# Squares ahead of a key split, scores split by group, root and second peer queries moved

## The chip, the cores and the metric

The kernel runs on all 8 cores of one Trainium2 chip. Each core computes 64 of the 512 tokens and reads the same weights; there is no communication between cores. The metric is device time in microseconds of the slowest core.

## The reference

A decoder layer on 512 tokens of width 1024, in float32: an RMS norm, projections, sparse (compressed, selected, windowed) and sliding-window attention, a residual, then a PEER feed-forward layer and a last norm. The PEER layer picks 16 experts out of 16384 for each token and each of 8 heads:

```python
q = (h @ wq).reshape(B, T, PEER_HEADS, 2, PEER_DKEY // 2)
s = jnp.einsum('bthcd,hcnd->bthcn', q, keys)
s1, i1 = lax.top_k(s[..., 0, :], 16);  s2, i2 = lax.top_k(s[..., 1, :], 16)
...
cs, ci = lax.top_k(cand, PEER_TOPK);  gate = jax.nn.softmax(cs, axis=-1)
act = jax.nn.gelu(einsum('cd,ced->ce', h, u[eidx]))
out = einsum('ce,ced->cd', gate * act, v[eidx])
```

Here h is the residual after the second norm, and u and v are tables of 16384 rows of 1024 numbers.

## The kernel before

Each engine has its own program, written out by hand, and the engines meet through semaphores (S["name"]); an engine executes strictly in the order written. The work has these stages.

**Projections.** x arrives transposed in 8 chunks. ScalarE rounds each to a high part (x_hi, L777), VectorE makes the low part (x_lo, L1250), and TensorE (PE) multiplies high and low parts in three passes. Five key and value matrices are treated alike: KC and VC in halves during the load (L382 to L388), then KS, KW and KSW: split_k (ScalarE, L740) makes the high part of the matrix, split_low (VectorE, L1038) its low part, project_k (PE, L370 to L374) multiplies. Between KS and KW, PE adds up the sum of squares of x (L487), for which ScalarE squares 8 chunks into two buffers (square, L746) and VectorE adds them (L1264). The result sets the norm factor.

**Attention.** The 64 tokens of a core are two waves of 32, and each wave takes 3 steps (s) of 2 groups, twelve half steps n in all. For each: scores(s) on PE (L424), shift(n) on VectorE (L1075), exponentials(n) on ScalarE (L752), scale(n) on VectorE (reciprocal of the sum and a multiply, L1089 to L1097), turn(n) on PE (a transpose, L433), keep_turned(n) on ScalarE (L765), weigh(s) on PE (L452). project_out (L471) makes the output, add_residual (L1322) the residual of a wave.

**Routing.** Wave and half of the heads give four rounds. turn_h (L605), peer_queries(wave, i) (L619; waits for two quarters of wq), keep_queries and turn_queries (L843, L628), peer_scores (L636); then route_first on VectorE finds the best pair (MAX8, L1175), gives the first expert (best_found, L1184) and the first eight (routed, L1154), and route_second the other eight. root on GpSimd (L933) makes the norm factor of h, which the gate exponentials (L861) use.

**Experts.** 64 tiles, n = 0 to 63: each is one expert for each of 128 (token, head) pairs. GpSimd gathers 128 rows of u and v (8 KB each, 1 MiB a tile, L996) into one of 9 slots; VectorE makes the dot product (dot, L1225), ScalarE its gelu (L869), VectorE the weight (L1237), ScalarE spreads it over a diagonal (L874), PE sums (mix, L665). Tiles 0 to 3 go into slots 4 to 7, tiles 4 to 7 into the same slots again, so gather(4 + j) waits for mix(j): slots 0 to 3 still hold the output weights (wo), slot 8 the turned probabilities. From tile 8 on all nine are used in turn. The last four tiles are gathered in halves. Work of the second wave stands between the tiles, by conditions on n. ScalarE uses tables of functions: Exp and Gelu are in different ones, and a load (ACT_TABLE_LOAD) stands where the function changes; copies need none.

SyncE issues the weight loads in a fixed order, some behind semaphores: w_out waits for the values (v_made), the first two quarters of wq for q_made, the last two for hid_made. GpSimd issues one small gather (first_got) ahead of gather 0.

## Time and profile before

| what | us |
|---|---|
| median of the three timed runs | 311.18 (310.69 to 311.66) |
| profiled execution | 311.95 |
| its span, slowest core (core 5) | 310.1 |
| spans of the eight cores | 305.6 to 310.1 |
| busy: PE, VectorE, ScalarE, GpSimd | 185.2, 183.6, 106.6, 104.9 |
| moved by DMA | 96.92 MB, mean 313 GB/s |
| first and second quarter of wq issued, core 5 | 60.8, 61.2 |
| the same, core 0 | 62.05, 62.5 |

A window row gives, for a stretch of the span: its length, the busy time of each engine with the number of instructions, the TensorE clock granted (1.00 is full speed), the busy share of the core's 16 DMA engines and what they moved in GB/s. Timeline rows give start, duration, engine, line and operation, tiles, and in brackets how long the engine was idle before and what released it. In the page, PE is TensorE, DVE VectorE, ACT ScalarE, POOL GpSimd. All times are from the start of a core's span.

### The profile page before, as it was taken

How to read it: one execution, taken by the hardware profiler on the slowest of the kernel's cores; microseconds unless marked ns; L12 is line 12 of the kernel's file. 1: busy time of each engine (PE TensorE's matmuls, PEld its weight loads, DVE VectorE, ACT ScalarE, POOL GpSimd, SP SyncE). 2: the span in 40 equal slices, each digit the busy share in tenths (PEclk: the TensorE clock that was granted, in tenths of full speed). 3: DMA queues.
4: the chain of work that ended last, by engine and by line, in shares of the span. 5: the costliest groups of instructions: out<-in, count | busy, mean ns of one | idle time of the engine just before them, and what ended most of it. 6: DMA issues, size and time to landing. Idle time of an engine off the chain costs nothing.

```text
span 310.1 us, 4344 instructions; the slowest of 8 cores (305.6 to 310.1 us)
## 1 busy us (share of the span) xinstructions
PE 185.2 (60%) x1528; PEld 94.4 (30%) x1528; DVE 183.6 (59%) x530; ACT 106.6 (34%) x263; POOL 104.9 (34%) x99
## 2 busy tenths in 40 slices
PE   7798999999998682823870565044433333332414
PEld 7686899355545440401320111010100000000001
DVE  2657661548369945688369877985444534545550
ACT  3648163349424531211251332036212234211232
POOL 0020004324046057321241586145563443437000
PEclk9799899999999998765765555555555555555555
DMA  6999999999995999999999999999999999999980
...
DMA packets 15461, 96.92 MB, mean 313 GB/s; under 512 B 1728, under 2 KB 2256, under 8 KB 6608
## 3 DMA queue, kind: packets, MB, share of 16 engines
...
q8 instruction: 12, 0.20, 0.2%
q14 instruction: 9, 0.07, 0.1%
HBM read 96.38 MB, written 0.26 MB: 312 GB/s over the span
## 4 chain that ended last, share of the span: by engine, by line
PE 32%; DMA 31%; DVE 21%; ACT 6%; issue 5%; POOL 2%; POOLq 1%; SPq 0%; DVEq 0%; ACTq 0%
DMA wo<-in_uv,expert 20%; DMA wo<-in_uv,tail 6%; PE ps L619 4%; PE ps L665 4%; DVE v_rows L1225 3%; DMA v_rows<-in_uv,expert 3%; DVE wo L1225 3%; PE ps L516 2%; PE ps L509 2%; DMA r<-in_xT 2%; PE ps L424 2%; ACT act_out L869 2%; DVE r L1264 2%; PE ps L382 1%; PE ps L409 1%
## 5 line engine op out<-in xcount | busy, mean ns | idle before, releaser
L665 PE MATMUL ps<-v_rows,rstd_b 128*32 128x256 f32 x304 | 37.7, 584 | 59.9 <-ACT rstd_b L874 53.4
L996 POOL DMA_INDIRECT v_rows<-in_uv,expert x36 | 43.7, 1213 | 59.7 <-PE ps L665 44.7
L1225 DVE CUSTOM_DVE_ANT_0 v_rows<-v_rows,r 128x1024 f32<-128x1024 f32 x38 | 46.5, 1224 | 24.0 <-DMA v_rows<-in_uv,expert 24.0
L869 ACT ACTIVATE act_out<-act_in,stat 128x1 f32<-128x1 f32 x64 | 18.9, 295 | 115.0 <-DVE act_in L1225 114.9
L665 PE MATMUL ps<-wo,rstd_b 128*32 128x256 f32 x208 | 27.1, 612 | 50.5 <-ACT rstd_b L874 50.1
L996 POOL DMA_INDIRECT wo<-in_uv,expert x24 | 31.0, 1292 | 37.9 <-PE ps L665 35.1
L1225 DVE CUSTOM_DVE_ANT_0 wo<-wo,r 128x1024 f32<-128x1024 f32 x26 | 31.9, 1227 | 16.5 <-DMA wo<-in_uv,expert 15.2
L665 PEld LDWEIGHTS ps<-v_rows,rstd_b 128*32 128x32 f32 x304 | 7.6, 134 | 87.3 <-ACT rstd_b L874 79.5
L1237 DVE SCALAR_TENSOR_TENSOR wgt<-act_out,rgsum,gate 128x1 f32<-128x1 f32 x64 | 14.0, 219 | 30.4 <-ACT act_out L869 30.3
L874 ACT ACTIVATE rstd_b<-own,wgt 128x32 f32<-128x32 f32 x64 | 20.6, 321 | 21.1 <-DVE wgt L1237 21.1
L665 PEld LDWEIGHTS ps<-wo,rstd_b 128*32 128x32 f32 x208 | 5.2, 136 | 71.9 <-ACT rstd_b L874 68.4
L619 PE MATMUL ps<-r 128*32 128x256 f32 x256 | 16.4, 414 | 0.0
L619 PEld LDWEIGHTS ps<-r 128*32 128x32 f32 x256 | 8.7, 120 | 7.7 <-issue 2.6
L752 ACT ACTIVATE r<-r,nmin 128x512 f32<-128x512 f32 (+1 forms) x12 | 7.7, 644 | 8.9 <-DVE nmin L1075 8.9
L409 PE MATMUL ps<-v_hi,x_hi 128*128 128x256 f32 (+2 forms) x32 | 9.9, 310 | 0.0
L410 PE MATMUL ps<-v_lo,x_hi 128*128 128x256 f32 (+2 forms) x32 | 9.5, 298 | 0.0
L411 PE MATMUL ps<-v_hi,x_lo 128*128 128x256 f32 (+2 forms) x32 | 9.5, 297 | 0.0
L963 POOL TENSOR_TENSOR r<-r,small 128x1024 f32<-128x1024 f32 x2 | 3.8, 1898 | 15.9 <-ACT r L295 15.9
L471 PE MATMUL ps<-wo,x_own 128*32 128x256 f32 x128 | 8.3, 383 | 0.0
L373 PE MATMUL ps<-x_lo,k_hi 128*128 128x512 f32 (+1 forms) x24 | 8.2, 354 | 0.0
L374 PE MATMUL ps<-x_hi,k_lo 128*128 128x512 f32 (+1 forms) x24 | 8.2, 354 | 0.0
L1250 DVE SCALAR_TENSOR_TENSOR x_lo<-r,k_raw,x_hi 128x512 fp32r<-128x512 f32 x8 | 6.6, 846 | 2.6 <-ACT x_hi L777 2.5
...
## 6 DMA issues: line engine op xcount, KB each, us to landing
r<-in_wq SPq DMA_DIRECT2D x4, 2048.0 KB, 22.4
r<-in_w_q SPq DMA_DIRECT2D x8, 512.0 KB, 17.2
r<-in_w SPq DMA_DIRECT2D x2, 2048.0 KB, 15.6
wo<-in_w_out SPq DMA_DIRECT2D x1, 4096.0 KB, 17.6
...
k_raw<-in_w_k SPq DMA_DIRECT2D x2, 512.0 KB, 12.7
...
```

The lines of the kernel that those rows point to most:

```text
L373: pe.matmul(dst, k_hi[:, n % 2, k, :], x_lo[:, k, cols], start=False, stop=False)
L409: pe.matmul(dst, x_hi[:, k, ts], v_hi[:, k, 0:width], start=(k == 0), stop=False)
L410: pe.matmul(dst, x_hi[:, k, ts], v_lo[:, k, 0:width], start=False, stop=False)
L411: mm = pe.matmul(dst, x_lo[:, k, ts], v_hi[:, k, 0:width], start=False, stop=(k == KD - 1))
L471: mm = pe.matmul(ps[c * WT:(c + 1) * WT, OUT_BANK, 0:QUARTER], oT[:, b, wave_tokens(wave)], wo[:, b, c * QUARTER:(c + 1) * QUARTER], start ...
L619: mm = pe.matmul(ps[hh * WT:(hh + 1) * WT, PQ_BANK[wave], 0:256], hT[:, b, c * WT:(c + 1) * WT], wq[2 * i + hh // 2][:, 2 * c + b, hh % 2 ...
L665: mm = pe.matmul(ps[c * WT:(c + 1) * WT, MIX_BANK[wave], 0:QUARTER], spread[:, n % 4, :], v_part(n)[:, c * QUARTER:(c + 1) * QUARTER], sta ...
L869: act.activation(act_out[:, n:n + 1], act_in[:, n:n + 1], ACT.Gelu_apprx_tanh, scale=stat[:, col:col + 1]).then_inc(S["geluded"], 1)
L874: act.activation(spread[:, n % 4, :], diag, ACT.Copy, scale=wgt[:, n:n + 1]).then_inc(S["spread_set"], 1)
L996: pool.indirect_dma_start(rows, None, table, bass.IndirectOffsetOnAxis(ap=at, axis=0)).then_inc(got, 16)
L1225: dve.tensor_tensor_reduce(u_part(n), u_part(n), h_reps[n // (TILES // 2)], 1.0, 0.0, ALU.mult, ALU.add, act_in[:, n:n + 1]).then_inc(S["d ...
L1237: dve.scalar_tensor_tensor(out=wgt[:, cols], in0=act_out[:, cols], scalar=rgsum[:, i:i + 1], in1=gate[:, i, s:s + BATCH], op0=ALU.mult, op ...
```

## The change

Nothing of the arithmetic changes; instructions change places, and a few waits with them.

- ScalarE squares chunks 0 to 3 ahead of the cast of KS, and VectorE adds their three sums ahead of the low part of KS. VectorE's small negation for the sinks (nsink) and its wait for `own` move behind the diagonal.
- scores(4) and scores(5) are issued group by group: the first group of step 4 ahead of turn_h(0), the second behind it; the first group of step 5 ahead of peer_scores(0, 0), the second behind it. The wait for the keys moves there too.
- GpSimd makes the root of h behind gather 0 instead of ahead of the small first gather.
- VectorE runs finish_h(0) and route_first(0) ahead of scale(8) and scale(9), and scale(10) ahead of dot(0).
- peer_queries(0, 1), turn_queries(0, 1) and peer_scores(0, 1), with their copies on ScalarE, move behind tiles 4, 5 and 6. The query results of the four rounds get PSUM banks 0, 7, 2, 2.
- turn(10) moves ahead of start_mix(0) on PE, keep_turned(10) ahead of tile(0) on ScalarE.

```diff
@@ -266,7 +266,7 @@
...
     H_SUM_BANK, HT_BANK, H_REP_BANKS = (1, 7), (4, 5), ((0, 4), (1, 7))
-    PQ_BANK, PQT_BANK, PS_BANK = (0, 2), (4, 5), (3, 4, 6, 3)
+    PQ_BANK, PQT_BANK, PS_BANK = (0, 7, 2, 2), (4, 5), (3, 4, 6, 3)
     MIX_BANK, F_SUM_BANK = (0, 1), 2
@@ -411,16 +411,16 @@
-            def scores(s):
+            def scores(s, groups=(0, 1)):
                 wave, kind, width = pair_of(s)
-                if s >= 1:
-                    pe.wait_ge(S["shifted"], 2 * s)
                 if s == 3:
...
                 kT = (ksT, kwT, kswT)[kind]
-                for g in range(2):
+                for g in groups:
                     rows = slice(g * HD, (g + 1) * HD)
+                    if s >= 1:
+                        pe.wait_ge(S["shifted"], 2 * s - 1 + g)
                     pe.matmul(scores_ps(g)[:, 0:width], qT[rows, wave, kind // 2, :], kT[rows, 0:width],
@@ -613,10 +613,11 @@
...
                     pe.wait_ge(S["h_spread"], 2)
+                    pe.wait_ge(S["shifted"], STEPS)
                 for b in range(2):
...
                         for hh in range(4):
-                            mm = pe.matmul(ps[hh * WT:(hh + 1) * WT, PQ_BANK[wave], 0:256], hT[:, b, c * WT:(c + 1) * WT],
+                            mm = pe.matmul(ps[hh * WT:(hh + 1) * WT, PQ_BANK[2 * wave + i], 0:256], hT[:, b, c * WT:(c + 1) * WT],
                                            wq[2 * i + hh // 2][:, 2 * c + b, hh % 2 * 256:hh % 2 * 256 + 256],
@@ -653,8 +654,7 @@
             def start_mix(wave):
-                if wave:
-                    pe.wait_ge(S["h_spread"], 4)
+                pe.wait_ge(S["h_spread"], 2 * wave + 2)
                 pe.matmul(ps[:, MIX_BANK[wave], 0:QUARTER], ident, h2[:, wave, :], start=True, stop=False)
@@ -671,27 +671,26 @@
+            scores(4, (0,))
             turn_h(0)
-            pe.wait_ge(keys_in, 16)
-            scores(4)
+            scores(4, (1,))
             peer_queries(0, 0)
...
             turn_queries(0, 0)
-            scores(5)
+            scores(5, (0,))
+            pe.wait_ge(keys_in, 16)
             peer_scores(0, 0)
+            scores(5, (1,))
             send_h(0)
...
             weigh(3)
-            peer_queries(0, 1)
             turn(8)
             turn(9)
-            turn_queries(0, 1)
-            peer_scores(0, 1)
             weigh(4)
+            turn(10)
             start_mix(0)
-            turn(10)
             for n in range(TILES):
@@ -710,10 +709,14 @@
...
                     project_out(1, 3)
+                if n == 4:
+                    peer_queries(0, 1)
                 if n == 5:
                     turn_h(1)
+                    turn_queries(0, 1)
                 if n == 6:
                     peer_queries(1, 0)
+                    peer_scores(0, 1)
                 if n == 7:
@@ -778,8 +781,10 @@
...
                     act.copy(k_hi[:, VC, halves[0]], k_raw[RAW_SLOT[VC]][:, halves[0]]).then_inc(S["vc_high"], 1)
+            for k in range(KD // 2):
+                square(k)
             split_k(KS)
-            for k in range(KD):
+            for k in range(KD // 2, KD):
                 square(k)
@@ -840,7 +845,7 @@
...
                     act.wait_ge(S["pq_turned"], at)
-                act.copy(q_rows, ps[:, PQ_BANK[at // 2], 0:256]).then_inc(S["pq_kept"], 1)
+                act.copy(q_rows, ps[:, PQ_BANK[at], 0:256]).then_inc(S["pq_kept"], 1)
@@ -890,19 +895,21 @@
...
             exponentials(11)
-            keep_queries(1)
             keep_turned(8)
             keep_turned(9)
-            keep_queries_turned(1)
+            keep_turned(10)
             for n in range(TILES):
...
                 if n == 0:
-                    keep_turned(10)
                     keep_turned(11)
...
                     keep_out(act, 1, NSA_PS[1], 0)
+                if n == 5:
+                    keep_queries(1)
+                if n == 6:
+                    keep_queries_turned(1)
                 if n == 7:
@@ -990,7 +997,6 @@
             scale_h(0)
-            root(S["h_mean"], H_COL[0] + 1, S["h_rstd"])
@@ -1010,6 +1016,8 @@
...
             for n in range(TILES - SPLIT):
+                if n == 1:
+                    root(S["h_mean"], H_COL[0] + 1, S["h_rstd"])
                 if n == 1 or (n and n % (TOPK // 2) == 0):
@@ -1254,15 +1262,18 @@
...
                                       ALU.subtract).then_inc(S["vc_low"], 1)
-            dve.wait_ge(own_in, 16)
-            own_step.add(dve.tensor_scalar(nsink[:, :], sink, -1.0, None, ALU.mult))
+
+            def add_squares(first, end):
+                for k in range(first, end):
+                    dve.wait_ge(S["squared"], k + 1)
+                    if k > 1:
+                        dve.wait_ge(S["squares_added"], k - 1)
+                    dve.tensor_tensor(square_sum, squares[:, 0, :] if k == 1 else square_sum, squares[:, k % 2, :],
+                                      ALU.add).then_inc(S["squares_added"], 1)
+
+            add_squares(1, KD // 2)
             split_low(KS)
-            for k in range(1, KD):
-                dve.wait_ge(S["squared"], k + 1)
-                if k > 1:
-                    dve.wait_ge(S["squares_added"], k - 1)
-                dve.tensor_tensor(square_sum, squares[:, 0, :] if k == 1 else square_sum, squares[:, k % 2, :],
-                                  ALU.add).then_inc(S["squares_added"], 1)
+            add_squares(KD // 2, KD)
             split_low(KW)
@@ -1273,6 +1284,8 @@
...
                               rstd[:, :].unsqueeze(2).to_broadcast([P, TT, P]), ALU.mult).then_inc(S["diagonal"], 1)
+            dve.wait_ge(own_in, 16)
+            own_step.add(dve.tensor_scalar(nsink[:, :], sink, -1.0, None, ALU.mult))
             for h in range(2):
@@ -1363,20 +1376,19 @@
...
             scale(7)
+            finish_h(0)
+            route_first(0)
             scale(8)
             scale(9)
-            finish_h(0)
-            route_first(0)
             shift(10)
...
             route_second(0)
+            scale(10)
             dve.wait_ge(S["h_spread"], 2)
...
                 dot(n)
-                if n == 0:
-                    scale(10)
                 if n == 5:
...
                     square_h(1)
```

On PE, behind the output projection of the first wave (L471): turning the residual (L605), scores (L424), peer queries (L619, after L620), sum of h (L644), turned queries (L628), peer scores (L636), spreading h (L652). Before:

```order
L605 MATMUL ps<-small,own 128x128 x2
L424 MATMUL ps<-ksT,qT 128x512 x2
L619 MATMUL ps<-r 32x256 x32
L644 MATMUL ps<-stat,own 128x1
L628 MATMUL ps<-small,q_rows 128x128 x2
L424 MATMUL ps<-kwT,qT 128x512 x2
L636 MATMUL ps<-keys,q_peer 32x128 x8
L652 MATMUL ps<-r,own 128x512 x2
```

After:

```order
L424 MATMUL ps<-ksT,qT 128x512
L605 MATMUL ps<-small,own 128x128 x2
L424 MATMUL ps<-ksT,qT 128x512
L620 MATMUL ps<-r 32x256 x32
L645 MATMUL ps<-stat,own 128x1
L629 MATMUL ps<-small,q_rows 128x128 x2
L424 MATMUL ps<-kwT,qT 128x512
L637 MATMUL ps<-keys,q_peer 32x128 x8
L424 MATMUL ps<-kwT,qT 128x512
L653 MATMUL ps<-r,own 128x512 x2
```

One scores matmul of each pair has gone ahead of the turned residual, and one behind the peer scores.

On ScalarE, from the spreading of h (L854, after L859) to the spread weight of tile 0 (L874, after L879): copies of turned probabilities (L765, after L768), exponentials (L752, after L755), copies of the second peer queries (L843, L849), gate exponentials (L861, after L866), gelu (L869, after L874). Before:

```order
L854 COPY r<-ps 128x512 [waits s_h_sent] x2
L765 COPY v_rows<-ps 128x256 [waits s_weighed,s_p_turned] x2
L752 ACTIVATE r,sums<-r,nmin 128x512 [waits s_shifted] x2
L843 COPY q_rows<-ps 128x256 [waits s_pq_turned,s_pq_made]
L765 COPY v_rows<-ps 128x512 [waits s_weighed,s_p_turned] x2
L849 COPY q_peer<-ps 128x256 [waits s_s_made,s_pq_turned]
L861 ACTIVATE gate,gsum<-gate,stat 128x16 [waits s_h_rstd,s_gated]
L869 ACT_TABLE_LOAD
L869 ACTIVATE act_out<-act_in,stat 128x1 [waits s_dotted]
L874 ACTIVATE rstd_b<-own,wgt 128x32 [waits s_weights_set]
```

After:

```order
L859 COPY r<-ps 128x512 [waits s_h_sent] x2
L768 COPY v_rows<-ps 128x256 [waits s_weighed,s_p_turned] x2
L755 ACTIVATE r,sums<-r,nmin 128x512 [waits s_shifted] x2
L768 COPY v_rows<-ps 128x512 [waits s_weighed,s_p_turned] x3
L866 ACTIVATE gate,gsum<-gate,stat 128x16 [waits s_h_rstd,s_gated]
L874 ACT_TABLE_LOAD
L874 ACTIVATE act_out<-act_in,stat 128x1 [waits s_dotted]
L879 ACTIVATE rstd_b<-own,wgt 128x32 [waits s_weights_set]
```

A third copy of turned probabilities, that of half step 10, now stands ahead of the gate exponentials and of the table load; the two copies of the second peer queries are gone from here.

On VectorE, from the end of the first routing (L1154, after L1162) to the first part of the second (L1200, after L1208): scale (L1089 to L1097, after L1097 to L1105) and shift (L1075, after L1083). Before:

```order
L1154 SCALAR_TENSOR_TENSOR expert<-picked 128x7 [waits s_dve_own]
L1075 ISA r,nmin<-t_n,ps 128x512 [waits s_p_turned,s_scored,s_t_n_set]
L1075 ISA nmin 128x1
L1075 ISA r,nmin<-t_n,ps 128x512 [waits s_p_turned,s_scored,s_t_n_set]
L1075 ISA nmin 128x1
L1200 MATCH_REPLACE r<-top,ps 128x128 [waits s_dve_own]
```

After:

```order
L1162 SCALAR_TENSOR_TENSOR expert<-picked 128x7 [waits s_dve_own]
L1097 TENSOR_SCALAR rsum<-sums 128x1 [waits s_expd]
L1099 RECIPROCAL rsum<-rsum 128x1 [waits s_dve_own]
L1105 TENSOR_SCALAR r<-r,rsum,gsig 128x512 [waits s_dve_own]
L1097 TENSOR_SCALAR rsum<-sums 128x1 [waits s_expd]
L1099 RECIPROCAL rsum<-rsum 128x1 [waits s_dve_own]
L1105 TENSOR_SCALAR r<-r,rsum,gsig 128x512 [waits s_dve_own]
L1083 ISA r,nmin<-t_n,ps 128x512 [waits s_p_turned,s_scored,s_t_n_set]
L1083 ISA nmin 128x1
L1083 ISA r,nmin<-t_n,ps 128x512 [waits s_p_turned,s_scored,s_t_n_set]
L1083 ISA nmin 128x1
```

Two scales now stand between the first routing and the shifts.

## Rows read from the trace of the kernel before

**Rows 1.** Spans and mean granted clock of two cores, from the view by core.
```profile
core 0: 309.8 us, clock 0.715
...
core 5: 310.1 us, clock 0.705
```

**Rows 2.** Stretches of core 5: engines busy, clock, DMA share, GB/s.
```profile
54.50:56.00 1.50, 1.50 (x10) 0.55 (x8) 1.12 (x2) 1.33 (x8) 0.00 (x0) 1.00 0.26 109
...
95.50:98.00 2.50, 1.73 (x32) 1.13 (x36) 2.33 (x10) 0.98 (x4) 1.52 (x2) 1.00 0.07 9
98.00:111.50 13.50, 10.53 (x149) 6.58 (x145) 11.55 (x47) 7.59 (x20) 3.89 (x5) 1.00 0.98 309
...
240.00:300.00 60.00, 19.21 (x144) 3.40 (x136) 29.97 (x63) 15.28 (x44) 21.73 (x17) 0.50 0.98 332
```

**Rows 3.** Timeline of GpSimd in core 5, gathers 0 and 4.
```profile
95.37 0.95 POOL L996 DMA_INDIRECT v_rows<-in_uv,expert  x1 [1.11 <-DVE expert L1184]
...
107.95 1.45 POOL L996 DMA_INDIRECT v_rows<-in_uv,expert  x1 [7.23 <-PE ps L665]
```

**Rows 4.** Core 0: gather 4 in its timeline, and a stretch.
```profile
109.20 1.45 POOL L996 DMA_INDIRECT v_rows<-in_uv,expert  x1 [7.20 <-PE ps L665]
...
99.00:112.00 13.00, 10.85 (x140) 6.39 (x132) 10.84 (x45) 7.46 (x19) 3.84 (x4) 1.00 0.95 318
```

**Rows 5.** Timeline of PE in core 5, key matrices and the sum of squares.
```profile
21.75 1.98 PE L370 MATMUL ps<-x_hi,k_hi 128*128 128x512 f32 x8
...
28.85 1.23 PE L487 MATMUL ps<-ones,r 128*128 128x1 f32 x8 [1.50 <-DVE r L1264]
29.94 3.46 PE L370 MATMUL ps<-x_hi,k_hi 128*128 128x512 f32 x8
```

**Rows 6.** ScalarE's cast of KS, and the landing of KW issued at 15.07.
```profile
20.42 1.05 ACT L740 CAST k_hi<-t_n 128x1024 fp32r<-128x1024 f32 x1 [2.96 <-PE ps L388]
...
k_raw<-in_w_k SPq DMA_DIRECT2D x1, 512.0 KB, 12.2
```

**Rows 7.** PE around the first peer queries; landings of wq's first and first two quarters.
```profile
85.84 1.13 PE L424 MATMUL ps<-ksT,qT 64*128 64x512 f32 x4
86.90 3.66 PE L619 MATMUL ps<-r 128*32 128x256 f32 x64
...
r<-in_wq SPq DMA_DIRECT2D x1, 2048.0 KB, 17.6
...
r<-in_wq SPq DMA_DIRECT2D x2, 2048.0 KB, 21.1
```

**Rows 8.** Core 0: start of the peer queries, landing of wq's second quarter.
```profile
88.14 1.07 PE L619 MATMUL ps<-r 128*32 128x256 f32 x16
...
r<-in_wq SPq DMA_DIRECT2D x1, 2048.0 KB, 23.9
```

**Rows 9.** Timeline of VectorE in core 5, first routing to scale(10).
```profile
93.20 0.49 DVE L1175 MAX8 top<-ps 128x8 f32<-128x128 f32 x2 [1.06 <-PE ps L636]
...
104.20 1.23 DVE L1225 CUSTOM_DVE_ANT_0 v_rows<-v_rows,r 128x1024 f32<-128x1024 f32 x1
...
105.73 0.55 DVE L1097 TENSOR_SCALAR r<-r,rsum,gsig 128x512 f32<-128x512 f32 x1
```

**Rows 10.** Timeline of ScalarE in core 5, gate exponentials to tile 1.
```profile
102.36 0.33 ACT L861 ACTIVATE gate<-gate,stat 128x16 f32<-128x16 f32 x1
...
102.80 1.28 ACT L869 ACT_TABLE_LOAD   x1
...
106.64 0.32 ACT L874 ACTIVATE rstd_b<-own,wgt 128x32 f32<-128x32 f32 x1 [0.88 <-DVE wgt L1237]
107.02 0.59 ACT L765 COPY v_rows<-ps 128x512 f32<-128x512 f32 x1
...
108.75 0.30 ACT L869 ACTIVATE act_out<-act_in,stat 128x1 f32<-128x1 f32 x1
109.34 0.32 ACT L874 ACTIVATE rstd_b<-own,wgt 128x32 f32<-128x32 f32 x1 [0.29 <-DVE wgt L1237]
```

## The prediction, made before the changed kernel was run

> **What bounds the kernel now.** I read the spans of the cores first [rows 1]. Core 5 is the slowest, 310.1 us, and core 0 ends 0.3 us before it. The profiled execution took 311.95 us, so 1.85 us lie outside the span; the median of the three timed runs is 311.18 us. The sums below are made on spans, and their difference is put on the median.
>
> Next come the stretches of core 5 with their DMA share [rows 2]. From 240 to 300 us the 16 DMA engines are busy 98% of the time and move 332 GB/s, while PE works 19 of 60 us and VectorE 30. So the long gather stage is set by bytes: 60 full gathers of 1 MiB and the last four experts in halves. From there on nothing an engine does faster shortens the run, and what counts is when this stream starts and whether it ever runs dry. It runs dry at two places: 54.5 to 56 us (share 0.26) and 95.5 to 98 us (share 0.07). The second is the gap between the last weight matrix and the first gather. The change aims at this gap: it lets gather 0 be issued sooner.
>
> Then the first gathers on GpSimd [rows 3]. Gather 0 is issued at 95.37; the stream shows bytes again at about 98.2, so an issue is followed by its first bytes after some 2.8 us. Gathers 0 to 3 fill slots 4 to 7, and gather 4 needs slot 4 back: it waits until the four matmuls of mix(0) (L665) are done, and starts at 107.95 after 7.23 us of idling. Four gathers are 4.19 MB; the stretch 98 to 111.5 moves 309 GB/s x 13.5 us = 4.17 MB [rows 2]. So their data ends at about 111.6, and gather 4, with bytes from 107.95 + 2.8 = 110.75 on, joins a stream still flowing, 0.85 us in hand. In core 0 gather 4 is issued at 109.20, with bytes from 112.0, and 318 GB/s over the 13 us up to 112 are 4.13 MB [rows 4]: its first four gathers end at about 112.1, so there the margin is nothing. **The gather stream has a second gate, mix(0), only 0 to 0.9 us behind the first.** An earlier gather 0 is worth only as much as mix(0) follows it.
>
> **The squares (first part).** PE is idle 1.5 us ahead of L487, waiting for the last sum of squares, and the eight matmuls of the next key matrix then take 3.46 us, where the same eight took 1.98 us at 21.75: 1.48 us lost at the lower of the two clock levels (1.2 instead of 2.4 GHz), which the rows before and after that wait show [rows 5]. ScalarE idles 2.96 us ahead of its cast at L740 [rows 6]. Four squares fill that idle time. Two of them wait for VectorE's first sum, so I expect the cast about 0.4 us later and PE's third key matrix at most 0.1 to 0.3 us later. All squares are then done by about 25 us instead of 27.7, and L487 starts right behind the third matrix, at 27.3. The fourth key matrix is issued after 15.07 and lands 12.2 us later, 27.4 [rows 6]; its cast takes 1.03 us, so PE starts it at 28.5 instead of 29.94: 1.44 us. If the clock stays up, 1.48 us more, less 0.3 us in which PE would wait for the low half of the fifth matrix: 2.6 us in all. I carry this gain on to the residual at 85 us, because PE is the engine of nearly every link of the chain of waits up to there. The moved nsink is one small instruction on VectorE, ahead of a wait for PE that hides it.
>
> **The chain to gather 0.** The scores of both groups of a step take 1.13 us, so one group costs about 0.53 once the overlap is off [rows 7]. One group goes into PE's wait for the residual, another behind the peer scores: 0.53 + 0.53 us. PE alone would bring the routing forward by 2.6 + 1.06 = 3.7 us (2.5 if the clock still falls). But peer_queries(0,0) starts at 86.90 and needs the second quarter of wq. The first is issued at 60.8 and lands after 17.6 us; the first two have a mean of 21.1 [rows 7], so the second, issued 0.4 us later, takes 24.6 and lands at 85.8. It can come earlier only by what the stream gains at the 54.5 to 56 us gap, at most 1.1 us (1.5 us x 0.74), and nothing if the slowest of the 16 engines had no gap. Middle: 0.55. So in core 5 the routing advances a = 1.1 + 0.55 + 0.53 = 2.2 us (bounds 1.6 and 3.7). In core 0, whose rows all stand 1.25 us later, the second quarter lands 23.9 us after 62.5, at 86.4, against a start at 88.14 [rows 8]: a = 1.7 + 0.55 + 0.53 = 2.8 us. Gather 0 gains another 0.5 us, since the probe gather (L996, first_got) and the root no longer stand right ahead of it; the root, one small instruction, now sits in GpSimd's wait ahead of gather 1 for the first routing. The weights' bytes end 0 to 1.1 us earlier, so the gap at 95.5 shrinks from 2.8 to about 1 us or nothing.
>
> **The chain to mix(0).** Here the change adds work, all of it ahead of slot 4's release. Before, from the first MAX8 (93.20) to the first dot (104.20) VectorE takes 11.0 us, then 3.75 us pass to gather 4: 14.75 us. Now scale(8) and scale(9) come after the first routing, where they used to fill VectorE's wait for the peer scores, and scale(10) comes ahead of dot(0); each is the 0.85 us from the dot's end (104.20 + 1.23 = 105.43) to scale(10)'s end (105.73 + 0.55 = 106.28) [rows 9]. So scale(10) ends 11.0 + 2.55 = 13.55 us after MAX8. PE turns it, and ScalarE copies it, 107.02 - 106.28 = 0.74 us later [rows 10]. Before, ScalarE made this copy after gelu(0); now keep_turned(10) stands ahead of the gate exponentials and of the load of gelu's table, which used to be hidden: exponential at 102.36, load from 102.80 to 104.08, gelu not to be asked for until the dot's end at 105.43. So behind the copy (0.59, 0.5 without the overlap) come 0.44 for the exponential, 1.28 for the table load, 0.59 from gelu to the spread (108.75 to 109.34), and 107.95 - 106.64 = 1.31 from the spread to gather 4. Sum: 13.55 + 0.74 + 0.5 + 0.44 + 1.28 + 0.59 + 1.31 = 18.4 us, which is **3.6 us more than 14.75**. Gather 4 thus moves by 3.6 - a: +1.4 us in core 5 (109.4), +0.8 in core 0 (110.0).
>
> The row of the table load shows 1.28 us and nothing behind it [rows 10]. The Trainium skill (ScalarE: Activation LUTs, What ACT_TABLE_LOAD costs) puts a drain of about 1.38 us beside it. By that rule the sum would be 1.4 us larger; and the time between load and gelu in the kernel before (104.08 to 105.43) can't tell the two apart.
>
> **The sum.** The stream's restart at gather 4 goes from 111.6 to 109.4 + 2.8 = 112.2 in core 5 (+0.6) and from 112.1 to 110.0 + 2.8 = 112.8 in core 0 (+0.7). The idle time of the DMA engines does not vanish: it moves from 95 to 98 us to about 109 to 112. Behind it, gathers 5 to 7 keep their distance (mix(1) shifts as mix(0) does), and from gather 8 on a backlog of several gathers hides the rest: peer_queries(0,1), 3.66 us, now lies in PE's wait between mix(4) and mix(5), and peer_scores(0,1) is needed only for gather 16. That cover is 3 or more gathers deep, about 10 us; were it gone, each would cost its length. Spans: core 5 310.7, core 0 309.8 + 0.7 = 310.5. That is +0.6 us on the span, 311.18 + 0.6 = **311.8 us**.
>
> **Rivals.** (1) The gap closes and nothing takes its place, because the stream doesn't wait for mix(0): 2.8 us of gap and 0.55 of earlier weights, 311.18 - 3.35 = 307.8. For it: the 7% share of rows 2. Against it: 3.6 us of added chain and a margin under 1 us. It would need gather 4 issued by about 105.5, some 4 us earlier than the sum above has it. (2) A moderate gain: the second wq quarter lands the full 1.1 us earlier, or its engines are served in another order, the clock stays up, and a reaches 3.7; then gather 4 moves by -0.1 us and core 5 wins what it has in hand, 0.95 us: 310.2, if core 0 does as well. (3) Slower: wq's second quarter lands no earlier, a = 1.6 in core 5, gather 4 moves by +2.0 us, of which 0.85 is in hand: +1.15 us in core 5; with the clock falling as before, core 0 has a = 2.5 and +1.1 or more: 312.3 to 313. This mechanism, the mix(0) chain, decides when a stays below 2.3 us. (4) Slower by what the table load hid: up to 105.43 - 104.08 = 1.35 us could have passed behind it unseen; on the path that gives 311.8 + 1.35 = 313.2. The page's rule on the drain, above, would be this case. (5) The change doesn't do what it says: PE still waits at the fourth matrix for its bytes; the chain work remains, a loses 1.4, and it ends as (3).
>
> **The numbers.** A measurement of this kernel can tell about 0.3%, 0.93 us, from no change. Forecast (310.3 to 312.1) 0.47; (1) 0.07, (2) 0.13, (3) with (5) 0.29, (4) 0.04. So faster 0.20, same 0.47, slower 0.33. The range leaves out the far gain and the largest losses: 309.8 to 313.2.
>
> **What would show it.** Right: L487 without a wait at 27.3; MAX8 at about 91; gather 0 at about 92.5; in ScalarE's rows copy, exponential, table load and gelu in one run without idling; mix(0) at 108.5 or later; a dip in the DMA share at 109 to 112. Wrong if gather 4 is issued before 107.5, or if that dip is missing.

## The result and the profile after

The changed kernel takes 317.81 us in the median (best 315.02) beside 311.83 us for the kernel before: ratio 1.0194, 95% interval 1.015 to 1.0239. It is **slower by 1.9%, 6 us**, where 311.8 us was forecast and 313.2 was the upper end. Some executions of either kernel have cores at a disturbed clock; ratios and mean spans leave those out. The kernels are also compared by their **mean core span**, over all cores and executions: 307.2 us before (in the first comparison with the experiments), 312.0 after, so +4.8 us; it averages over more than the slowest core does. The rest of the 6 us is that the cores lie further apart: the slowest stands 3.3 us above the mean of its execution, in the kernel before 2.0 to 2.8. For the experiments, **d** is the difference of this mean to that of the kernel before in the same comparison (306.6 to 307.8).

The profiled execution took 317.43 us. Its cores take 308.6 to 315.6 us; core 3 is the slowest and is read below:

```profile
core 3: 315.6 us, clock 0.700
```

**The front of the kernel did what was expected.** PE in core 3, third and fourth key matrix (it answers to [rows 5]):

```profile
22.21 2.11 PE L370 MATMUL ps<-x_hi,k_hi 128*128 128x512 f32 x8
...
27.79 0.95 PE L487 MATMUL ps<-ones,r 128*128 128x1 f32 x8
28.59 2.11 PE L370 MATMUL ps<-x_hi,k_hi 128*128 128x512 f32 x8
```

The first eight matmuls of the fourth matrix take 2.11 us instead of 3.46, because the wait ahead of L487 is gone and the clock stays at 1.00 (2.4 GHz). The cores start the third matrix at different times (19.7 to 23.2 us), so later rows are compared by their distance from that start (KS). VectorE, the first routing, core 3 after (answers to [rows 9]):

```profile
90.94 0.50 DVE L1183 MAX8 top<-ps 128x8 f32<-128x128 f32 x2 [2.12 <-PE ps L637]
```

90.94 - 22.21 = 68.73 us behind KS, where it was 93.20 - 21.75 = 71.45 [rows 5, 9]: 2.72 us gained (2.0 to 2.9 over the cores). Then GpSimd in core 3, gathers 0 and 1 with the root between them, and gathers 4 and 5 (answer to [rows 3]):

```profile
93.11 0.94 POOL L1002 DMA_INDIRECT v_rows<-in_uv,expert  x1 [5.54 <-DVE expert L1192]
94.12 0.57 POOL L940 TENSOR_TENSOR stat<-stat,half 128x1 f32<-128x1 f32 x1
95.06 0.98 POOL L1002 DMA_INDIRECT v_rows<-in_uv,expert  x1 [0.38 <-DVE expert L1162]
...
110.27 1.00 POOL L1002 DMA_INDIRECT v_rows<-in_uv,expert  x1 [11.79 <-PE ps L665]
115.59 1.56 POOL L1002 DMA_INDIRECT v_rows<-in_uv,expert  x1 [4.33 <-PE ps L665]
```

Gather 0 comes 2.7 us earlier after KS (in cores 1, 4 and 6 only 2.0 to 2.2). But from gather 0 to gather 4 it is now 17.16 us instead of 12.58 [rows 3], and **from gather 4 to gather 5 5.32 us**, where it was 111.24 - 107.95 = 3.29. The kernel before, GpSimd, gather 5:

```profile
111.24 0.95 POOL L996 DMA_INDIRECT v_rows<-in_uv,expert  x1 [1.84 <-PE ps L665]
```

ScalarE in core 3 shows the chain that the prediction described (answers to [rows 10]):

```profile
105.65 0.58 ACT L768 COPY v_rows<-ps 128x512 f32<-128x512 f32 x1 [6.08 <-PE ps L433]
106.13 0.31 ACT L866 ACTIVATE gate<-gate,stat 128x16 f32<-128x16 f32 x1
...
106.55 1.28 ACT L874 ACT_TABLE_LOAD   x1
107.85 0.29 ACT L874 ACTIVATE act_out<-act_in,stat 128x1 f32<-128x1 f32 x1
```

Copy, exponential, table load and gelu run without idling. What it did not describe is PE there:

```profile
99.62 1.09 PE L452 MATMUL ps<-v_rows,vals 128*64 128x128 f32 x16 [2.45 <-ACT v_rows L768]
104.50 1.12 PE L433 MATMUL ps<-small,r 128*128 128x128 f32 x4 [3.78 <-DVE r L1105]
105.41 1.06 PE L658 MATMUL ps<-own,small 128*128 128x256 f32 x2
108.88 1.08 PE L665 MATMUL ps<-v_rows,rstd_b 128*32 128x256 f32 x8 [2.41 <-ACT rstd_b L879]
109.89 1.12 PE L433 MATMUL ps<-small,r 128*128 128x128 f32 x4
111.68 1.97 PE L452 MATMUL ps<-v_rows,vals 128*64 128x128 f32 x16 [0.67 <-ACT v_rows L768]
113.59 0.69 PE L460 MATMUL ps<-r,vc 32*64 32x128 f32 x4
114.21 1.08 PE L665 MATMUL ps<-v_rows,rstd_b 128*32 128x256 f32 x8
```

It waits 2.45 and 3.78 us where the second peer queries used to stand and 2.41 us ahead of mix(0), and from turn(10) on everything takes nearly twice its time. Stretches of core 3 (columns as in [rows 2]: the last three are granted clock, DMA share, GB/s):

```profile
99.00:101.00 2.00, 1.09 (x16) 0.85 (x16) 1.90 (x12) 0.57 (x2) 0.00 (x0) 1.00 0.95 258
101.60:118.00 16.40, 10.41 (x74) 5.79 (x78) 10.06 (x30) 5.44 (x15) 2.55 (x2) 0.50 0.61 205
109.00:112.00 3.00, 2.33 (x16) 1.11 (x18) 1.60 (x5) 0.78 (x2) 1.00 (x1) 0.50 0.03 11
116.00:118.50 2.50, 2.50 (x32) 1.21 (x28) 1.78 (x6) 0.91 (x3) 1.15 (x1) 0.54 0.03 7
```

The clock is 0.50 (1.2 GHz) from 101.6 to 118 us; before, it was 1.00 throughout 98 to 111.5 [rows 2]. The stream runs dry twice, at 109 to 112 us and again at 116 to 118.5. Wider stretches, core 5 before and then core 3 after:

```profile
86.00:100.00 14.00, 13.03 (x168) 6.82 (x172) 11.53 (x54) 5.51 (x14) 7.40 (x10) 1.00 0.76 271
107.00:121.00 14.00, 8.51 (x128) 4.53 (x128) 7.00 (x14) 3.97 (x12) 8.00 (x8) 1.00 0.99 317
150.00:200.00 50.00, 23.67 (x220) 6.91 (x220) 38.40 (x141) 13.78 (x39) 22.83 (x19) 0.56 0.99 326
```

```profile
86.00:100.00 14.00, 10.39 (x99) 5.41 (x92) 10.20 (x53) 5.34 (x14) 5.65 (x7) 1.00 0.79 256
107.00:121.00 14.00, 11.44 (x124) 6.20 (x128) 6.44 (x16) 4.73 (x14) 3.89 (x4) 0.60 0.51 186
150.00:200.00 50.00, 29.13 (x240) 8.44 (x240) 35.91 (x118) 16.38 (x46) 23.47 (x20) 0.56 0.93 317
```

Length times (1 - share) is the time in which the DMA engines stood still, by the mean of the 16. The first gap is about as long as before: 3.4 us, now 2.9. From 107 to 121 us it was 0.1 and is **6.9 us**. From 150 to 200 us it was 0.5 and is 3.5; this third dry spell, near 183 us, is there in cores 1, 2, 3 and 6 (2 to 4.5 us), not in cores 0, 4, 5 and 7.

The traces show how a delay gets there. GpSimd idles 10.2 us ahead of gather 25 in both kernels, until the mix of tile 16 frees its slot. Core 5 before, and core 3 after:

```profile
173.89 1.90 POOL L996 DMA_INDIRECT v_rows<-in_uv,expert  x1 [10.23 <-PE ps L665]
```

```profile
132.14 0.42 DVE L1339 TENSOR_TENSOR r<-ps,small 128x256 f32<-128x256 f32 x1 [4.38 <-PE ps L605]
...
180.63 1.90 POOL L1002 DMA_INDIRECT v_rows<-in_uv,expert  x1 [10.24 <-PE ps L665]
```

Gather 25 comes 158.4 us behind KS instead of 152.1, and gather 16, which waits for the experts of the second routing, 121.1 instead of 114.8. One new wait lies ahead of it: VectorE needs the turned residual of the second wave (L605), which stands behind the late second peer queries on PE, and idles 4.38 us. In cores 0 and 1 this wait is 3.1 and 5.2 us, in the kernel before there is none over 0.6 us. In cores 2 and 6 VectorE waits 3.1 us for the sum of h of the second wave (L645) instead, which stands behind still more of PE's work; before, that wait was at most 1.9 us. The four cores with the dry spell are those whose gather 25 comes latest, 157.9 to 160.3 us behind KS; in the other four it is 154.0 to 155.8.

### The profile page after: what moved, and what is told of

It is laid out like the page before. It is cut to its first block, busy times and chain, and to the rows that moved or that the text cites. A ratio compares the mean times of both kernels' runs of the same rounds, so it can differ in the third digit from the quotient of the medians.

```text
span 315.6 us, 4345 instructions; the slowest of 8 cores (308.6 to 315.6 us)
## 1 busy us (share of the span) xinstructions
PE 192.0 (61%) x1528; PEld 96.1 (30%) x1528; DVE 182.3 (58%) x530; ACT 106.0 (34%) x263; POOL 105.3 (33%) x99
## 4 chain that ended last, share of the span: by engine, by line
PE 40%; DMA 28%; DVE 17%; ACT 6%; issue 5%; POOL 2%; SPq 0%; POOLq 0%; DVEq 0%; ACTq 0%
DMA wo<-in_uv,expert 19%; DMA wo<-in_uv,tail 7%; PE ps L620 6%; PE ps L665 5%; PE ps L471 3%; DVE v_rows L1233 3%; PE ps L424 2%; PE ps L516 2%; DVE wo L1233 2%; PE ps L509 2%; DMA r<-in_xT 2%; PE ps L653 2%; ACT act_out L874 2%; PE ps L370 2%; PE ps L382 2%
## 5 line engine op out<-in xcount | busy, mean ns | idle before, releaser
L1002 POOL DMA_INDIRECT v_rows<-in_uv,expert x36 | 44.5, 1236 | 71.6 <-PE ps L665 53.5
L874 ACT ACTIVATE act_out<-act_in,stat 128x1 f32<-128x1 f32 x64 | 18.9, 295 | 106.5 <-DVE act_in L1233 106.5
L1233 DVE CUSTOM_DVE_ANT_0 wo<-wo,r 128x1024 f32<-128x1024 f32 x26 | 31.8, 1223 | 15.1 <-DMA wo<-in_uv,expert 14.9
L879 ACT ACTIVATE rstd_b<-own,wgt 128x32 f32<-128x32 f32 x64 | 20.6, 321 | 20.9 <-DVE wgt L1245 20.1
L620 PE MATMUL ps<-r 128*32 128x256 f32 x256 | 19.1, 395 | 1.9 <-issue 1.2
L620 PEld LDWEIGHTS ps<-r 128*32 128x32 f32 x256 | 8.8, 113 | 11.4 <-issue 6.0
L755 ACT ACTIVATE r<-r,nmin 128x512 f32<-128x512 f32 (+1 forms) x12 | 7.7, 646 | 9.1 <-DVE nmin L1083 9.1
L433 PE MATMUL ps<-small,r 128*128 128x128 f32 x40 | 7.6, 316 | 4.0 <-DVE r L1105 4.0
L471 PE MATMUL ps<-wo,x_own 128*32 128x256 f32 x128 | 9.6, 430 | 0.0
L768 ACT COPY v_rows<-ps 128x512 f32<-128x512 f32 (+1 forms) x12 | 5.8, 508 | 10.0 <-PE ps L433 10.0
L452 PE MATMUL ps<-v_rows,vals 128*64 128x128 f32 x80 | 6.6, 310 | 3.9 <-ACT v_rows L768 3.9
```

The lines of the kernel that those rows point to most:

```text
L471: mm = pe.matmul(ps[c * WT:(c + 1) * WT, OUT_BANK, 0:QUARTER], oT[:, b, wave_tokens(wave)], wo[:, b, c * QUARTER:(c + 1) * QUARTER], start ...
L620: mm = pe.matmul(ps[hh * WT:(hh + 1) * WT, PQ_BANK[2 * wave + i], 0:256], hT[:, b, c * WT:(c + 1) * WT], wq[2 * i + hh // 2][:, 2 * c + b, ...
L755: act.activation(p, p, ACT.Exp, bias=nmin[:, n:n + 1], scale=-1.0, accum_out=sums[:, n:n + 1]).then_inc(S["expd"], 1)
L874: act.activation(act_out[:, n:n + 1], act_in[:, n:n + 1], ACT.Gelu_apprx_tanh, scale=stat[:, col:col + 1]).then_inc(S["geluded"], 1)
L879: act.activation(spread[:, n % 4, :], diag, ACT.Copy, scale=wgt[:, n:n + 1]).then_inc(S["spread_set"], 1)
L1002: pool.indirect_dma_start(rows, None, table, bass.IndirectOffsetOnAxis(ap=at, axis=0)).then_inc(got, 16)
```

## Experiments

Each run is given with d and with two distances, from gather 0 to 4 and from 4 to 5. The kernel before has 12.6 (12.58 to 12.68 over the cores) and 3.3 us, the changed kernel d = +4.8, 17.2 and 5.3 us in every core.

**One part back at a time.** First the second peer queries, with their turning, scores and copies, back ahead of turn(8):

```diff
             weigh(3)
+            peer_queries(0, 1)
             turn(8)
             turn(9)
+            turn_queries(0, 1)
+            peer_scores(0, 1)
             weigh(4)
```

> The changed kernel with the second peer queries (0,1), their turning and their scores back in their old place, ahead of turn(8) and turn(9); everything else of the change stays. Theory A (two causes: the added work ahead of mix(0), and PE's clock, which fell at 101.6 us in core 3 because PE idled 2.45 and 3.78 us where the queries used to be, so that weigh(5) took 1.97 us instead of 1.09 and the output projection 2.79 instead of 1.5): PE stays at full clock up to mix(3), gather 4 comes 16.4 us after gather 0 instead of 17.16, gather 5 3.3 us after gather 4 instead of 5.32; about 2.5 to 3 us of the 6 come back, ratio to the kernel before 1.008 to 1.012. Rival B (the added work ahead of mix(0) is the whole loss, and the queries' place doesn't matter): ratio stays at 1.019.

Measured: 1.0122 (1.0082 to 1.0163), d = +3.6; distances 16.2 to 16.7 and 4.8 to 5.3. The ratio is near theory A's, but d gives back 1.2 us only, and the mechanism isn't theory A's, since the clock did not stay up: PE, core 3 of this run, still waits 2.83 us ahead of mix(0) and then runs weigh(5) at half speed:

```profile
106.80 0.64 PE L664 MATMUL ps<-v_rows,rstd_b 128*32 128x256 f32 x8 [2.83 <-ACT rstd_b L877]
...
108.70 1.97 PE L452 MATMUL ps<-v_rows,vals 128*64 128x128 f32 x16 [0.68 <-ACT v_rows L766]
```

So with the queries in their old place the wait ahead of mix(0), which the added chain makes, is enough to lower the clock.

Then scale(10), turn(10) and keep_turned(10) back as well:

```diff
             weigh(4)
-            turn(10)
             start_mix(0)
+            turn(10)
...
                 if n == 0:
+                    keep_turned(10)
                     keep_turned(11)
```

> As e1_pq_back, and scale(10), turn(10) and keep_turned(10) are back in their old places too (behind dot(0), behind start_mix(0), behind tile(0)). What stays: squares, split scores, root behind gather 0, first routing ahead of scale(8) and scale(9). Theory A: gelu's table load is hidden again, only 1.7 us of scales stay ahead of mix(0): gather 4 comes 14.3 us after gather 0 (12.58 in the kernel before, 17.16 in the changed one), gather 5 3.3 us behind it; the front gains 2.8 us, so mix(0) ends 0.5 to 1 us earlier than before the change: ratio 0.996 to 1.000. Rival C (a later cause, behind tile 8, holds part of the loss): ratio stays above 1.005.

Measured: 311.66 us in one execution, d = +0.2; distances, over the six cores that the means count, 14.2 to 14.7 in five and 15.4 in one, and 3.3 to 3.7 in four and 5.3 in two. This is close to theory A. The scale(10) group is the largest single part: 3.6 - 0.2 = 3.4 us. That holds most of the fallen clock too, as the second distance shows.

Then the scores unsplit, with scale(8) and scale(9) still behind the routing:

> Squares and root as in the run of those two alone, and scale(8) and scale(9) behind the first routing; scores unsplit. The mean span of undisturbed cores was 1.8 us longer with this and the split scores than without. Theory A (the order of VectorE costs most of it): gather 0 to gather 4 is 14.2 to 15 us as there, ratio 0.998 to 1.002. Theory B (the split scores cost it): gather 0 to gather 4 is 12.6 to 13.9, ratio 0.994 to 0.997.

Measured: 0.9969 (0.9919 to 1.002), d = -0.6; gather 0 to 4 14.2 to 14.3 us in all but one core (15.9). Theory A by the distance; the ratio is at the upper end of theory B's range, and its interval covers both.

And the scales ahead of it again, which leaves squares and root alone:

```diff
+            scale(8)
+            scale(9)
             finish_h(0)
             route_first(0)
-            scale(8)
-            scale(9)
```

> The kernel before with only two parts of the change: four squares ahead of the third key matrix's split, and the root of h behind gather 0. Scores as whole pairs, first routing behind scale(8) and scale(9), peer queries in the old place. Theory A: the front gains 3.15 us, gather 0 is issued 3.6 us earlier and mix(0) follows by 3.1 us, so the stream neither runs dry nor waits: 3 us faster, ratio 0.990. If the split scores had brought 0.5 us each as the prediction had it, this kernel would issue gather 0 about 1 us later than the changed one; if splitting costs (each half takes as long as the pair: 1.12 us in the changed kernel), it issues it 0.4 us earlier.

Measured: 309.80 and 310.16 us, d = -1.6, about half of the 3 us that theory A had. Gather 0 stands 70.3 us behind KS, against 70.8 in four cores of the changed kernel (70.9 in core 3), so splitting the scores costs 0.4 us there. Since two executions give no interval, the same kernel ran again:

> The kernel before with the squares and the root alone moved, again, for an interval: the first time two runs gave 309.80 and 310.16 beside 311.4. Theory A (gather 0 comes 3.3 us earlier after the third key matrix, but mix(0) waits for the second peer queries, which wait 0.9 to 3.4 us for the third quarter of wq): ratio 0.993 to 0.997, mean span about 305.6 beside 307.2. Theory B (a chance of two runs): 0.999 to 1.001.

Measured: **0.9927 (0.9902 to 0.9952)**, 308.82 us, d = -2.1, slightly better than theory A; distances 12.6 in five cores, 13.7, 15.0 and 16.3 in the others, and 3.3. Gather 0 gains 3.3 us (70.34 behind KS, 73.62 before). This gain shrinks at gather 4 because in some cores the second peer queries, still ahead of mix(0) on PE, start late. PE in core 7 of the first of these runs:

```profile
92.09 0.66 PE L452 MATMUL ps<-v_rows,vals 128*64 128x128 f32 x8 [0.79 <-ACT v_rows L764]
96.15 5.11 PE L619 MATMUL ps<-r 128*32 128x256 f32 x64 [3.40 <-issue]
```

The row names no releaser. The last quarter of wq is issued there at 67.2 us and the slowest landing of the four takes 28.9, so it comes at 96.1, if the slowest is the last; the wait ends at 96.15. The queries then take 5.11 us instead of 3.66, at a clock of 0.50 from 96 to 99 us. From gather 0 to 4 it is 15.7 us in that core, 12.6 in core 2.

So the parts, by d: squares and root -1.6 to -2.1; the scales behind the routing +1.0 to 1.5; the split +0.8 by d, +0.2 by the means themselves (307.2 and 307.4), so these small differences are known to half a microsecond at best; the scale(10) group +3.4; the late queries +1.2. They add up to +4.8 because each is the difference to the step before it; in another order they would be others: on squares and root alone the late queries cost -0.2 - (-2.1) = 1.9 us (below).

**The split** can be read from rows as well: PE in core 3 after, around turn_h(0) (answers to [rows 7]):

```profile
82.18 1.12 PE L424 MATMUL ps<-ksT,qT 64*128 64x512 f32 x2
83.23 0.44 PE L605 MATMUL ps<-small,own 128*128 128x128 f32 x2
83.60 1.12 PE L424 MATMUL ps<-ksT,qT 64*128 64x512 f32 x2
84.65 3.66 PE L620 MATMUL ps<-r 128*32 128x256 f32 x64
```

One group alone takes 1.12 us, both together took 1.13 [rows 7]. The two work on different 64 rows of the array and ran side by side. The Trainium skill (TensorE: Matmul & The Clock Gate, Part 3: Packing small matmuls) says that tiles in distinct row groups run concurrently; by these rows the trace agrees, and the split gives that up.

**ScalarE's order.** The changed kernel with one copy moved back:

```diff
             keep_turned(9)
-            keep_turned(10)
             for n in range(TILES):
                 tile(n)
                 if n == 0:
+                    keep_turned(10)
                     keep_turned(11)
```

> The changed kernel with keep_turned(10) alone back behind tile(0) on ScalarE; scale(10) and turn(10) stay where the change has put them. Theory A (the gate exponential and the table load stand on the path only because of the copy ahead of them): load and exponential run at about 100 us, gelu follows the end of dot(0), gather 0 to gather 4 becomes 14.8 to 15.2 us instead of 17.2, the clock still falls (gather 4 to gather 5 stays at 5.3): ratio 1.011 to 1.014. Theory B (VectorE's order, scale(10) ahead of dot(0), costs the time): 16.5 us or more, ratio 1.017 to 1.020.

Measured: 1.0065 (1.0028 to 1.0102), d = +1.4; gather 0 to 4 14.9 us in every core, 4 to 5 5.3 in five and 3.4 to 3.7 in three. Theory A in the distance, with a larger gain than expected; in those three cores the clock is back at 1.00 soon after mix(0). ScalarE, core 2: the load stands where nobody waits for it.

```profile
99.86 1.28 ACT L874 ACT_TABLE_LOAD   x1
103.51 0.29 ACT L874 ACTIVATE act_out<-act_in,stat 128x1 f32<-128x1 f32 x1 [2.36 <-DVE act_in L1233]
```

**The clock.** Discarded matmuls were added to the changed kernel, first as one block in the place of the peer queries:

```diff
             weigh(3)
+            extra_queries()
             turn(8)
```

> The changed kernel with 32 extra matmuls of the peer queries' shape in the queries' old place; their result is thrown away, and the real ones stay behind tile 4. Theory A (clock): PE doesn't fall to the lower clock before mix(3), though it has 3.7 us more to do: gather 5 3.3 us after gather 4, ratio 1.008 to 1.013, as e1_pq_back. Rival B (the queries' place or PE's load counts, not the clock): no gain or a loss, ratio 1.019 or more.

Measured: 1.0177 (1.0139 to 1.0215), d = +4.9; distances 16.2 to 16.8 and 5.3: the clock fell all the same, in core 3 from 108.6 us on instead of 101.6, behind the idle time ahead of mix(0). So neither theory was tested. But it has about the distances of the first run of this section, with d = +4.9 instead of +3.6: nearly the same work stands in the old place, and only the real queries, their turning and scores are late. That is 1.3 us for their being late, with the clock fallen alike. The discarded matmuls then went into the idle times themselves:

```diff
             turn(9)
+            fill(20)
             weigh(4)
+            fill(54)
             turn(10)
             start_mix(0)
+            fill(38)
             for n in range(TILES):
```

> The changed kernel with discarded matmuls placed in TensorE's idle time around weigh(4), turn(10) and mix(0) (20 + 54 + 38 of the form of the peer queries, results not used). Theory A (with the second peer queries gone TensorE idles ahead of mix(0), its granted clock falls from 1.00 to 0.50, and the steps between mix(0) and mix(1) take twice as long): the clock stays at 1.00 from 97 to 120 us, gather 4 to gather 5 is 3.3 us again instead of 5.3, gather 0 to gather 4 about 16.3 instead of 17.2, and 2 to 2.9 us of the 6 lost come back: ratio 1.009 to 1.013. Theory B (the chain over ScalarE and VectorE sets both distances, the clock is a bystander): distances stay 17.2 and 5.3, ratio 1.017 to 1.020.

Measured: 317.3 us in one execution, d = +5.6. Each took 0.115 us, so 54 of them held up turn(10) by 2.7 us, and gather 0 to 4 was 20.4 us. But the clock stayed at 1.00 and gather 4 to 5 was 3.3. With 10, 30 and 17 of them:

> As the run with discarded matmuls before, but 10 + 30 + 17 of them: there each took 0.115 us, twice what had been reckoned, and they held up turn(10) by 3 us and mix(0) by as much, while the clock did stay at 1.00 and gather 4 to gather 5 was 3.3 us. Theory A (the fallen clock is a part of the loss of its own): clock 1.00 throughout, gather 0 to gather 4 16.2 to 16.6 us instead of 17.2, gather 4 to gather 5 3.3 instead of 5.3; mean span of the undisturbed cores 2 us or more under the changed kernel's 312.0; ratio 1.010 to 1.013. Theory B (the stream is as late whatever the clock): 312 again, ratio 1.017 to 1.020.

Measured: 1.0074 (1.0035 to 1.0112), d = +1.9; distances 16.2 to 16.3 and 3.3 in every core. Theory A, with a larger gain than expected. **The fallen clock costs 4.8 - 1.9 = 2.9 us**: about 0.9 ahead of gather 4 and 2.0 behind it. The Trainium skill (TensorE: Matmul & The Clock Gate, Why this matters for your kernels) advises against idle gaps between bursts of matmuls; the trace agrees, with 0.50 granted behind waits of 2.45 and 3.78 us in the changed kernel, and 1.00 with the gaps filled. A stretch of core 3 in this run, beside the 0.60 and 0.51 above:

```profile
107.00:121.00 14.00, 12.02 (x181) 6.78 (x174) 7.86 (x19) 3.90 (x13) 9.34 (x8) 1.00 0.76 258
```

Both remedies together:

> The changed kernel with keep_turned(10) back behind tile(0) and 10 + 29 discarded matmuls ahead of turn(10). Theory A (ScalarE's copy ahead of the table load, and the fallen clock, are together the whole of what mix(0) and mix(1) lose beside VectorE's order): gather 0 to gather 4 14.0 to 14.5 us, gather 4 to gather 5 3.3; mean span 307.3 to 308.3, ratio 1.000 to 1.004. Theory B (the two overlap, and one alone has all the gain): mean span 309 as with the copy alone, ratio 1.006.

Measured: 1.0054 (1.0032 to 1.0077), d = +0.9; gather 0 to 4 14.5 us, 4 to 5 3.3 in five cores and 4.6 to 4.8 in three. The ratio lies between the theories. The two overlap (3.4 and 2.9 alone, 3.9 together), and in three cores the clock fell in spite of the fill.

**Late queries on a good base.** The good base is the kernel with squares and root alone. To it the late second queries are added, all else as before:

```diff
-            peer_queries(0, 1)
             turn(8)
             turn(9)
-            turn_queries(0, 1)
-            peer_scores(0, 1)
             weigh(4)
```

> The kernel before with three parts of the change: squares, root, and the second peer queries behind tile 4; scores unsplit, scale(8), scale(9), scale(10), turn(10) and keep_turned(10) in their old places. Theory A (with squares and root alone the second peer queries wait up to 3.4 us for the third quarter of wq, and mix(0) with them): gather 0 to gather 4 is 12.2 to 12.6 us in all cores, gather 4 to gather 5 3.3, time 308.3 to 309.3, ratio 0.991 to 0.994. Theory B (the queries also kept TensorE's clock up): 12.6 to 13 and then 5.3 us from gather 4 to 5 at a granted clock of 0.50, ratio 0.998 to 1.003.

Measured: 1.0028 (0.9994 to 1.0063), d = -0.2; distances 13.0 to 13.4 and 3.8 to 5.3. Theory B: the wait for wq is gone, and the clock with it. PE in core 6:

```profile
103.47 1.11 PE L433 MATMUL ps<-small,r 128*128 128x128 f32 x4 [4.34 <-DVE r L1103]
104.51 1.08 PE L665 MATMUL ps<-v_rows,rstd_b 128*32 128x256 f32 x8
```

The same with that idle time filled by 12 and 34 discarded matmuls:

> Squares, root and late second peer queries, as in the run of these three, with 12 + 34 discarded matmuls in TensorE's idle time ahead of weigh(4) and of turn(10). Theory A (there only the fallen clock took the gain away): gather 0 to gather 4 12.3 to 12.8 us instead of 13.4, gather 4 to gather 5 3.3 instead of 5.3, mean span 305.0 or less, ratio 0.990 to 0.994, below squares and root alone. Theory B (late queries lose their gain elsewhere, at tiles 4 to 6): mean span 306 to 307.5, ratio 0.997 to 1.002.

Measured: 0.996 (0.9938 to 0.9983), d = -1.9; distances 12.6 and 3.3 in every core. The distances are theory A's, and d nearly; the ratio lies between the two. The profiled execution's slowest core, core 1 (307.8 us, the others 302.4 to 305.1), has 4.0 us of idle DMA time between 150 and 200 us.

Last, the real queries in that idle time instead of discarded ones, in the good base and in the changed kernel:

```diff
             start_mix(0)
+            peer_queries(0, 1)
             turn(10)
...
-                if n == 4:
-                    peer_queries(0, 1)
```

> Squares and root moved, scores unsplit, the scales in their old places, and the matmuls of the second peer queries where TensorE idled 4.3 us ahead of turn(10), without discarded matmuls; their turning and scores stay behind tiles 5 and 6. Theory A (the queries hold the clock there as the discarded matmuls did, the third quarter of wq has landed by then, and mix(5) and the second wave are no longer held up by 3.7 us of queries): gather 0 to gather 4 12.6 us in all cores, gather 4 to gather 5 3.3, idle time of the DMA engines from 150 to 200 us under 1.2 in every core, mean span 2.3 to 3 us under that of the kernel before, ratio 0.988 to 0.992. Theory B (the dry spell near 180 us comes from the late scores, not from the late queries): it stays in some cores, ratio 0.994 to 0.997.

Measured: 0.9947 (0.9927 to 0.9967), d = -1.5; distances 12.6 to 13.3 and 3.3 to 3.7. Better than late queries, not better than squares and root alone. Cores 5, 6 and 7 have 1.7 to 2.6 us of idle DMA time from 150 to 200 us, as theory B had it. That the late scores cause it isn't shown: in the next run they stand as late, and the spell is missing. In the changed kernel the queries went directly behind weigh(4), ahead of turn(10) and of start_mix(0):

> The changed kernel with nothing altered but the place of the second peer queries' matmuls: ahead of turn(10) instead of behind mix(4). Theory A (of the 4.8 us that the mean span lost, the fallen clock and the late queries had about 3.5): gather 0 to gather 4 16.2 to 16.6 us, gather 4 to gather 5 3.3 to 4, no dry spell above 1.2 us from 150 to 200; mean span 1.5 to 2 us over that of before, ratio 1.006 to 1.009. Theory B (the 2.4 us of idle time behind start_mix alone lets the clock fall): gather 4 to gather 5 4.8 to 5.3 in most cores, mean span 3 us or more over before, ratio 1.011 to 1.015.

Measured: 1.0166 (1.014 to 1.0193), d = +4.7; distances 16.5 to 18.9 and 4.9 to 5.4. Worse than either theory. PE in core 1:

```profile
100.76 1.98 PE L452 MATMUL ps<-v_rows,vals 128*64 128x128 f32 x16 [2.46 <-ACT v_rows L767]
102.67 5.67 PE L620 MATMUL ps<-r 128*32 128x256 f32 x64
```

The 2.46 us of waiting ahead of weigh(4) had already lowered the clock, the queries took 5.67 us instead of 3.66, turn(10) came at 108.27, 2.5 us later behind KS than in core 3 of the changed kernel, and ahead of mix(0) the clock fell again. The third dry spell is gone there (0.3 to 0.7 us in seven cores), though gather 25 is as late as 158 us behind KS in two of them: there the stream itself runs later, with up to 8.3 us of idle time from 107 to 121 us.

**The best ratio** is that of squares and root alone, 0.9927, faster than both kernels. The intervals of the two versions with late or moved queries on the good base (0.996 and 0.9947) overlap it.

## Why the prediction was wrong

The signs that the prediction named all came: L487 without a wait, MAX8 at 90.94, the unbroken run on ScalarE, mix(0) at 108.88, a DMA share of 0.03 at 109 to 112 us; only gather 0, at 93.11, was 0.6 us late. They all lie ahead of or at mix(0), and the largest miss lies behind it.

**Squares.** Right, and more than said: 2.6 us were forecast, and from KS to the step behind L487 (L494) it is 14.84 us instead of 17.99, 3.15 less.

**Second quarter of wq.** It was expected to hold the first peer queries back, so that a would be 2.2 us. It did not: in core 3 they start at 84.65, straight behind the scores, and so they do in every core. The prediction had taken the issue of wq as fixed. SyncE issues it behind a wait for PE's q_made, and it moved with PE: 58.13 - 22.21 = 35.92 us behind KS, before 60.81 - 21.75 = 39.06. The gap at 54.5 to 56 us [rows 2] is gone. In core 3 a was 2.7, which is 3.15 for the squares less 0.44 for the split.

**Split scores.** The term of 0.53 + 0.53 us was wrong. The two groups had been taken for one after the other; they ran at the same time. From project_out (L471) to the queries it is 4.34 us instead of 3.90, so the first split cost 0.44 us; from the turned queries to MAX8 it is 2.13 instead of 2.14, so the second gained nothing.

**Gather 0 another 0.5 us.** Wrong: from MAX8 to gather 0 it is 2.17 us in both kernels, since the gather waits for the expert, not for the root.

**The chain to mix(0).** The mechanism was right on VectorE and ScalarE, and 3.6 us were forecast. From MAX8 to gather 4 it became 110.27 - 90.94 = 19.33 us beside 14.75, that is 4.6. The missing 0.9 is PE: turn(10) 1.12 us for 0.66 and mix(0) 1.08 for 0.64. Behind the table load nothing was hidden, against rival 4: it begins at 106.55 and takes 1.28, and gelu begins at 107.85. The Trainium skill (ScalarE: Activation LUTs, What ACT_TABLE_LOAD costs) puts a drain of about 1.38 us there; here the measurement decides against it.

**"Behind it, gathers 5 to 7 keep their distance (mix(1) shifts as mix(0) does)": the step that failed.** It assumed that the work between the two mixes takes as long as before. Turn(11), weigh(5), weigh_compressed and mix(1) took 1.12, 1.97, 0.69 and 1.08 us at 1.2 GHz, before 0.66, 1.09, 0.43 and 0.64, and gather 4 to 5 took 2.0 us more. Behind KS gather 4 comes 88.06 us instead of 86.20, 1.9 us later (1.4 forecast), but gather 5 93.38 instead of 89.49, 3.9 us later. The prediction had weighed the clock only at the key matrices; the second peer queries were costed as work taken off PE, and not as the work that kept PE going while it waited for VectorE. The same omission stands in the chain to mix(0): its added 3.6 us are a wait of PE, and with the queries back in place this wait alone lowered the clock (distances 4.8 to 5.3). On the good base the late queries alone did it in most cores (3.8 to 5.3). So either part of the change is enough, and the fitted fill shows what both cost together, 2.9 us.

**"Cover 3 or more gathers deep."** The queries at mix(4) were costed at nothing. In d the late queries cost 1.2 or 1.3 us, by two pairs of runs, and 1.9 on the good base with the clock that they cost there. The reason given was cover in gathers; what was passed over is VectorE, which needs the second wave's turned residual and sum of h from PE behind these queries (the waits of 3.1 to 5.2 us above), and hands its delay to gather 16 and, over mix(16), to gather 25. What part of the 1.2 us this path has was not tested.

An estimate from these rows: 1.9 us for gather 4 less the 0.85 in hand, 2.0 for gather 5 and 1.2 for the late queries make 4.2 of the 4.8 us.

Rival 3 was right in sign and gate, mix(0), but by luck: its condition, a second quarter of wq that holds the queries back, did not occur, and it ended at 313 us with neither the clock nor the late dry spell.

## What to carry to other kernels

When matmuls are moved away from a stretch in which TensorE waits for other engines, cost the TensorE instructions behind the waits at the lower clock too: here that was 16 us, from 101.6 to 118 us. Two matmuls on different halves of the rows took 1.13 us together and 1.12 us each when apart: look at what a pair takes before splitting it. And where a stream has two gates, a gain at the first is worth only what the second has in hand; a table load or a copy that hid behind the first gate is then on the path.

## What the runs showed that had not been expected

Discarded matmuls, fitted to the gaps, took 2.9 us off a kernel. The length of one wait does not tell whether the clock falls: in the last run above the queries took 5.67 us in core 1, while in the good base, behind a wait of much the same length, 2.31 us, they took 3.66 in core 6. In the first run of squares and root alone two short waits, of 0.79 and 0.99 us, came before the clock fell in core 0:

```profile
92.85 5.35 PE L619 MATMUL ps<-r 128*32 128x256 f32 x64 [0.99 <-issue]
...
94.00:95.00 1.00, 1.00 (x16) 0.69 (x12) 0.97 (x7) 0.19 (x2) 0.69 (x2) 0.50 1.08 459
```

And where gather 0 comes 3.3 us earlier, the queries wait up to 3.4 us for wq, a wait that was absent before: the slowest quarter took up to 28.9 us to land, before 25.3 at most. That the gathers slow these weights is likely, since both move through the core's 16 DMA engines, but no run tested it alone.
